# Four buffers for the late dense units, the expert scatter moved, and one pass taken out of a loop

### What is the reference?

```python
def trunk_layer(x, cond, p, router_w, router_bias, rope=None, ctx_k=None, ...):
    mod = (jnp.matmul(jax.nn.silu(cond), p['w_ada']) + p['b_ada'])[:, None, :]
    sh1, sc1, g1, sh2, sc2, g2 = jnp.split(mod, 6, axis=-1)
    h = rmsnorm(x, p['norm1']) * (1 + sc1) + sh1
    q, k, v, gq, gk, gv, gg, lr_f, lr_b, ga, gb = _split_proj(jnp.matmul(h, p['w_in']))
    ...
    o_attn = block_attention(q * HEAD_DIM ** -0.5, k_all, v_all)
    ...
    o_gla, s_f, s_b = bidirectional_gla(gq, gk, gv, la_f, la_b, s0_f, s0_b)
    ...
    merged = jax.nn.sigmoid(ga) * jnp.matmul(o_attn, p['w_pa']) + jax.nn.sigmoid(gb) * jnp.matmul(o_gla, p['w_pb'])
    x = x + g1 * jnp.matmul(merged, p['w_out'])
    h2 = rmsnorm(x, p['norm2']) * (1 + sc2) + sh2
    x = x + g2 * grouped_moe(h2, router_w, router_bias, p['w_gate'], p['w_up'], p['w_down'])

def grouped_moe(h, router_w, router_bias, w_gate, w_up, w_down):
    ...   # best group, top 2 inside it, gates per token and expert
    act = jax.nn.silu(jnp.einsum('nd,edf->nef', hf, w_gate)) * jnp.einsum('nd,edf->nef', hf, w_up)
    y = jnp.einsum('nef,efd->nd', act * gates[..., None].astype(act.dtype), w_down)
```

### What was edited?

In the fill list the pieces of w_ada now come first and the four of w_pa after them, each followed by an empty place. From the unit of w_pa on, the dense units of a layer use four of the six buffers in turn; the other two take the first two gate/up units of expert pair 0, loaded ahead of the dense unit four places after w_pa. `place_units` works out each unit's buffer, its load count there, and the unit that it must wait for. In the expert pairs the scatter of the pair before moves from between the two transposes to between the two gate/up halves, and VectorE adds the scattered pair before it activates the next. TensorE's first pass is written out ahead of the loop, and the number of passes is read after it.

```diff
--- before.py
+++ after.py
@@ -138,11 +138,8 @@
     ada = [("ada", a) for a in range(ADA)]
     pa = [("pa", m) for m in range(4)]
 
-    if l + 1 < LAYERS:
-        return gates + [ada[8], HOLE, pa[0], HOLE, pa[1], HOLE, ada[9], HOLE, pa[2], HOLE, pa[3], HOLE, ada[10], HOLE,
-                        ada[11]]
-    return gates + [ada[6], HOLE, pa[0], HOLE, pa[1], HOLE, ada[7], HOLE, pa[2], HOLE, pa[3], HOLE, ada[8], HOLE,
-                    ada[9]]
+    units = [ada[a] for a in (range(VECTOR_ADA[-1] + 1, ADA) if l + 1 < LAYERS else range(6, ADA - 2))]
+    return gates + [slot for unit in units + pa for slot in (unit, HOLE)]
 
 
 def early_units(l):
@@ -179,35 +176,61 @@
     return 2 * l + n + 2
 
 
-def dense_order():
-
-    out = [(0, "ada", a) for a in FIRST_ADA[:2]] + HALVED + [(0, "ada", a) for a in FIRST_ADA[2:]]
-    for l in range(LAYERS):
-        out += [(l, "ada", a) for a in early_units(l)]
-        if l == 0:
-            out.append((l, "ada", VECTOR_ADA[0]))
-        for n in range(len(IN_UNITS)):
-            if (l, "in", n) not in HALVED:
-                out.append((l, "in", n))
-            if l == 0 and n == 2:
-                out.append((l, "ada", VECTOR_ADA[1]))
-        for kind, n in fill_list(l):
-            if kind == "ada" or (kind, n) == ("pa", 0):
-                out.append((l, kind, n))
-            elif kind == "gate" and n % 2 == 0:
-                out.append((l, "gates", n // 2))
-                if l == 0 and n in (0, 2):
-                    out.append((l, "ada", VECTOR_ADA[2 + n // 2]))
-        out += [(ll, "ada", a) for ll, a in front(l)[:1]] + [(l, "pb", 0)] + [(ll, "ada", a) for ll, a in front(l)[1:]]
-        out += [(l, "out", 0), (l, "out", 1)] + [(ll, "ada", a) for ll, a in tail(l)]
+def layer_units(l):
+
+    out = [] if l else [(0, "ada", a) for a in FIRST_ADA[:2]] + HALVED + [(0, "ada", a) for a in FIRST_ADA[2:]]
+    out += [(l, "ada", a) for a in early_units(l)]
+    if l == 0:
+        out.append((l, "ada", VECTOR_ADA[0]))
+    for n in range(len(IN_UNITS)):
+        if (l, "in", n) not in HALVED:
+            out.append((l, "in", n))
+        if l == 0 and n == 2:
+            out.append((l, "ada", VECTOR_ADA[1]))
+    for kind, n in fill_list(l):
+        if kind == "ada" or (kind, n) == ("pa", 0):
+            out.append((l, kind, n))
+        elif kind == "gate" and n % 2 == 0:
+            out.append((l, "gates", n // 2))
+            if l == 0 and n in (0, 2):
+                out.append((l, "ada", VECTOR_ADA[2 + n // 2]))
+    out += [(ll, "ada", a) for ll, a in front(l)[:1]] + [(l, "pb", 0)] + [(ll, "ada", a) for ll, a in front(l)[1:]]
+    out += [(l, "out", 0), (l, "out", 1)] + [(ll, "ada", a) for ll, a in tail(l)]
     return out
 
 
-ORDER = dense_order()
+ORDER = [key for l in range(LAYERS) for key in layer_units(l)]
 PLACE = {key: n for n, key in enumerate(ORDER)}
 HALVES_IN = 16 * len(HALVED)
 
-BEFORE = [max(PLACE[(l, "out", 1)], *(PLACE[(ll, "ada", a)] for ll, a in window(l))) + 1 for l in range(LAYERS)]
+
+AHEAD = 2
+NARROW = RING - AHEAD
+
+
+def place_units():
+
+    slot, turn, prior, expert_slot = [], [], [], []
+    last, loads = [None] * RING, [0] * RING
+    cycle = list(range(RING))
+    for l in range(LAYERS):
+        units = layer_units(l)
+        wide = units.index((l, "pa", 0))
+        for j in range(len(units)):
+            at = cycle[(j if j < wide else wide + (j - wide) % NARROW) % RING]
+            slot.append(at)
+            prior.append(last[at])
+            turn.append(loads[at] + 1)
+            last[at], loads[at] = len(slot) - 1, loads[at] + 1
+        ahead = [cycle[(wide + NARROW + i) % RING] for i in range(AHEAD)]
+        cycle = ahead + slot[-NARROW:]
+        expert_slot.append(cycle)
+    return slot, turn, prior, expert_slot
+
+
+SLOT, TURN, PRIOR, EXPERT_SLOT = place_units()
+FIRST = [sum(len(layer_units(ll)) for ll in range(l)) for l in range(LAYERS + 1)]
+AHEAD_AT = [PLACE[(l, "pa", 0)] + NARROW for l in range(LAYERS)]
 
 
 def build(nc, xT, consts, params, lparams, w_ada, w_in, w_pa, w_pb, w_out, w_gu, w_down,
@@ -395,7 +418,7 @@
             n = PLACE[key]
             kts = 4 if key[1] in ("pa", "pb") else KT
             w = IN_UNITS[key[2]][1] if key[1] == "in" else UNIT // kts
-            return ring[:, n % RING, 0:kts * w].rearrange("p (k n) -> p k n", k=kts), n
+            return ring[:, SLOT[n], 0:kts * w].rearrange("p (k n) -> p k n", k=kts), n
 
 
 
@@ -403,7 +426,7 @@
         def expert_space(l, u, in_more):
             if in_more and u in MORE:
                 return (more[:, 0, :], more[:, 1, :], mixer[:, NT:NT + UNIT])[u]
-            return ring[:, (BEFORE[l] + u) % RING, :]
+            return ring[:, EXPERT_SLOT[l][u], :]
 
         def gu_unit(l, kh, e, in_more):
             return expert_space(l, 2 * kh + e, in_more).rearrange("p (c j k n) -> p c j k n", c=2, j=2, k=KH // 2)
@@ -453,6 +476,14 @@
                 for part in range(2):
                     expert_part(l, MORE_PAIR, u, part, more_full[l][u], True)
 
+            def first_expert(l, u):
+
+                unit_before = max(n for n in range(FIRST[l], FIRST[l + 1])
+                                  if SLOT[n] == EXPERT_SLOT[l][u] and (u >= AHEAD or n < AHEAD_AT[l]))
+                sp.wait_ge(*used(unit_before))
+                for part in range(2):
+                    expert_part(l, 0, u, part, moe_full[l][u])
+
             def expert_use(l, q):
 
                 rows = [(m_rows[l], q * 3 + i) for i in (-1, 0, 1)]
@@ -470,35 +501,35 @@
 
             n = 0
             for l in range(LAYERS):
-                while n < BEFORE[l]:
-                    if n >= RING:
-
-                        sp.wait_ge(*used(n - RING))
+                while n < FIRST[l + 1]:
+                    if n == AHEAD_AT[l]:
+                        for u in range(AHEAD):
+                            first_expert(l, u)
+                    if PRIOR[n] is not None:
+
+                        sp.wait_ge(*used(PRIOR[n]))
                     if ORDER[n] == (l, "gates", 0):
                         if l:
                             sp.wait_ge(m_hg[l - 1], passes * (4 * PAIRS) + 5)
                         sp.dma_start(cst[:, C_LATE:CW], consts[:, C_LATE:CW]).then_inc(in_late, 16)
-                    if l and n - BEFORE[l - 1] < RING:
-
-                        sp.wait_ge(*expert_use(l - 1, passes * PAIRS)[n - BEFORE[l - 1]][1])
+                    if l and n - FIRST[l] < RING:
+
+                        sp.wait_ge(*expert_use(l - 1, passes * PAIRS)[EXPERT_SLOT[l - 1].index(SLOT[n])][1])
                     def load(key, cols, full):
                         flat = unit(key)[0].rearrange("p k n -> p (k n)")
                         sp.dma_start(flat[:, cols], unit_src(key)[:, cols]).then_inc(full, 16)
 
-                    load(ORDER[n], slice(0, UNIT // 2) if ORDER[n] in HALVED else slice(None), dense_full[n % RING])
+                    load(ORDER[n], slice(0, UNIT // 2) if ORDER[n] in HALVED else slice(None), dense_full[SLOT[n]])
                     n += 1
                     if n == RING:
                         for key in HALVED:
                             load(key, slice(UNIT // 2, UNIT), in_late)
 
-                for u in range(RING):
-                    sp.wait_ge(*used(n - RING + u))
-                    for part in range(2):
-                        expert_part(l, 0, u, part, moe_full[l][u])
-                    if u == 1:
-                        sp.wait_ge(merged, 4 * (l + 1))
-                        more_unit(l, 0)
-                        more_unit(l, 2)
+                sp.wait_ge(merged, 4 * (l + 1))
+                more_unit(l, 0)
+                more_unit(l, 2)
+                for u in range(AHEAD, RING):
+                    first_expert(l, u)
                 sp.wait_ge(ssum, 2 * l + 2)
                 more_unit(l, 1)
                 with sp.Fori(1, MORE_PAIR) as pr:
@@ -528,7 +559,7 @@
             def full(*key):
 
                 w, n = unit(key)
-                pe.wait_ge(dense_full[n % RING], 16 * (n // RING + 1))
+                pe.wait_ge(dense_full[SLOT[n]], 16 * TURN[n])
                 return w
 
             def ada_a(l, a):
@@ -954,7 +985,6 @@
                     mm.then_inc(m_rowmm[l], 1)
                 pe.wait_ge(ada_mod, ada_before_experts(l) + len(pre + post))
                 pe.wait_ge(routed, l + 1)
-                passes = pe.snap(pe.value_load(npass[0:1, l:l + 1], min_val=1, max_val=4))
 
                 for s_ in (m_gwt[l], m_rows[l], *m_gu[l], m_at[l], *m_dn[l], m_scat[l]):
                     pe.sem_inc(s_, 1)
@@ -1028,6 +1058,8 @@
                                     mm.then_inc(m_gu[l][half], 1)
                             if not (kh and part):
                                 mm.then_inc(m_rows[l], 1)
+                        if kh == 0 and not first:
+                            scatter(q - 1)
 
                     def down(k, n):
                         for e in range(2):
```

(19 more changed lines are left out.)

### What does the profiler show before the change?

The page is one execution under the profiler, slowest core; times in us unless marked ns, Lnnn a source line. Parts: engine busy times, 40 slices in busy tenths (PEclk is TensorE's granted clock), DMA queues, the critical chain, the costliest instruction groups (busy, mean ns, idle before and its releaser), DMA issues.

```text
span 1015.1 us, 13671 instructions
## 1 busy us (share of the span) xinstructions
PE 965.7 (95%) x4910; PEld 566.2 (56%) x4910; DVE 383.4 (38%) x1011; ACT 237.9 (23%) x521; POOL 99.9 (10%) x85
## 2 busy tenths in 40 slices
PE   9999999989989999999899999999899899999997
PEld 3458876767845443443344688777686444344333
DVE  4098513782261222222351421248635222222134
ACT  2213223520023222221140312343201222222121
POOL 0000004631100000000000000066310000000000
PEclk9999999999999999999999999999999999999999
DMA  9999462156999999999997524240877999989993
GB/s 391 383 397 410 181 247 97 72 235 243 403 367 407 410 422 363 424 421 423 426 425 323 223 94 157 83 167 1 343 287 285 401 402 423 423 363 422 421 422 124
DMA packets 37378, 317.48 MB, mean 313 GB/s; under 512 B 4280, under 2 KB 4432, under 8 KB 5328
## 3 DMA queue, kind: packets, MB, share of 16 engines
q1 hardware_dynamic: 36144, 311.28, 75.1%
q0 software_dynamic: 1184, 5.53, 1.3%
HBM read 314.93 MB, written 1.86 MB: 312 GB/s over the span
## 4 chain that ended last, share of the span: by engine, by line
PE 77%; DMA 13%; DVE 4%; ACT 3%; issue 1%; SPq 0%; ACTq 0%; DVEq 0%
PE ps L1023 18%; DMA ring<-w_gu 12%; PE ps L563 11%; PE ps L1035 7%; PE ps L717 7%; PE ps L912 5%; PE ps L981 3%; PE ps L898 3%; PE ps L735 3%; PE ps L830 2%; PE ps L576 2%; PE ps L996 1%; DMA ring<-w_ada 1%; PE ps L673 1%; PE ps L543 1%
## 5 line engine op out<-in xcount | busy, mean ns | idle before, releaser
L1023 PE MATMUL ps<-ring,tmq 128*64 128x512 f32 x928 | 214.1, 602 | 17.2 <-DMA ring<-w_gu 13.7
L1023 PEld LDWEIGHTS ps<-ring,tmq 128*64 128x64 f32 x928 | 68.2, 138 | 143.6 <-issue 126.1
L563 PE MATMUL ps<-more,ring 128*128 128x256 f32 x512 | 114.3, 381 | 0.5 <-ACT more L1092 0.5
L1035 PE MATMUL ps<-ring,tmq 128*64 128x512 f32 x512 | 113.8, 596 | 0.0
L563 PEld LDWEIGHTS ps<-more,ring 128*128 128x128 f32 x512 | 96.1, 190 | 15.5 <-issue 2.5
L1856 DVE TENSOR_TENSOR tmq<-tmq,ps 128x256 f32<-128x256 f32 x32 | 13.5, 422 | 206.5 <-ACT tmq L1347 206.5
L1092 ACT ACTIVATE tmq<-ps 128x256 f32<-128x256 f32 (+3 forms) x124 | 55.6, 462 | 149.0 <-PE ps L717 62.8
L1035 PEld LDWEIGHTS ps<-ring,tmq 128*64 128x64 f32 x512 | 35.2, 137 | 65.7 <-issue 62.1
L717 PE MATMUL ps<-ring,more 128*128 128x512 f32 (+1 forms) x192 | 69.9, 523 | 0.0
L1867 DVE SCALAR_TENSOR_TENSOR x<-ps,mod,x 128x128 f32<-128x128 f32 x256 | 67.6, 342 | 1.9 <-PE ps L981 1.9
L1347 ACT ACTIVATE tmq<-ps 128x256 f32<-128x256 f32 x32 | 12.3, 384 | 226.6 <-PE ps L1023 226.6
(11 more groups left out here) (256 smaller groups left out, 1036.0 us busy)
## 6 DMA issues: line engine op xcount, KB each, us to landing
ring<-w_gu SPq DMA_DIRECT2D x116, 1024.0 KB, 14.3
ring<-w_down SPq DMA_DIRECT2D x64, 1024.0 KB, 12.4
ring<-w_ada SPq DMA_DIRECT2D x24, 2048.0 KB, 10.9
ring<-w_in SPq DMA_DIRECT2D x14, 2048.0 KB, 17.1
ring<-w_out SPq DMA_DIRECT2D x4, 2048.0 KB, 11.1
more<-w_gu SPq DMA_DIRECT2D x8, 1024.0 KB, 14.1
cst<-consts SPq DMA_DIRECT2D x2, 2080.0 KB, 15.8
ring<-w_in SPq DMA_DIRECT2D x4, 1024.0 KB, 24.1
```

Of the source, the lines that this page charges most:

```text
L563: mm = pe.matmul(ps[:, 5, i * NT:(i + 1) * NT], w[:, k, m * P:(m + 1) * P], h[:, k, :], start=k == 0, stop=k == KT - 1)
L1023: mm = pe.matmul(ps[r:r + SLOTS, half, :].rearrange("p (j n) -> p j n", j=2), hg[:, k, e, 0:SLOTS], gu_unit(l, kh, e, in_more)[:, part, :, ...
L1035: mm = pe.matmul(ps[r:r + SLOTS, 2 + n, :], at_[:, k, r:r + SLOTS], down_unit(l, k // 2)[:, e, k % 2, n * 512:(n + 1) * 512], start=k == 0 ...
```

### How long did it take before?

| | before |
|---|---|
| time, median of 3 runs | 1016.75 us (1015.66 to 1017.27) |
| profiled execution: its time, its span | 1016.9 us, 1015.1 us |
| granted TensorE clock, mean | 0.994 |
| TensorE busy | 965.7 us (95%) |
| gate/up matmuls (L1023), busy; idle before them | 214.1 us; 17.2 us, of it 13.7 behind the loads of w_gu |
| down matmuls (L1035), scatter matmuls (L981), busy | 113.8 us, 58.6 us |
| chain of waits, by engine | PE 77%, DMA 13%, DVE 4%, ACT 3% |
| weights from HBM | 314.93 MB, 312 GB/s over the span |

### Faster or slower?

The kernel now needs 2.9% more time.

The changed kernel takes 1048.89 us (median of 4 runs, 1048.66 to 1049.62), the kernel before 1017.01 us beside it. The ratio is 1.0294, with a 95% interval of 1.0266 to 1.0323: slower by 31.9 us. The profiled span is 1046.9 us, 31.8 more than before.

A forecast was written before the change was run, and what follows sets the result against it. In the expert pairs TensorE and the weight stream were taken to bound the time almost equally. The terms, 2 x (3 + 0.8 - 1.1) + 0.5, some 6 us slower, gave a forecast of 1021.5 us, between 1011 and 1028.

The forecast's parts named there:

- The scatter's place: Expert pairs: scatter moved between the gate/up halves leaves TensorE standing about 1.3 us in seven pairs, 9 us in a layer.
- The waits that the scatter was to fill: Expert pairs: scatter fills at most 7.5 us idle per layer; DMA stands some 3 us more; 3 us net loss.
- Between the layers: Step between the layers: the pass-count read and the skipped branch come back once, at about 0.5 us.
- The read ahead of the experts: Ahead of the first gate/up: reading the pass count later removes 1.08 us of issue, 1.1 us per layer in the sum.
- The early load of two expert units: Weight loads: they only trade places with the last two dense units, bringing no bytes forward; given nothing.
- The fill list: Linear attention: last two turns 1.6 us longer each, two early ones about 1.2 us shorter each; 0.8 us more per layer.

### Why was the prediction wrong?

The direction was forecast, slower, but 1021.5 us with 1028 at most; 1048.89 us were measured, against 1017.01 before. The main cause of the outcome is the scatter's new place in the expert pairs, which makes TensorE wait for VectorE and, longer, for one copy that ScalarE does late. With the scatter alone put back where it was (and VectorE's order with it), the changed kernel took 1023.65 us: 25.2 of the 31.9 us lost are gone.

- **The scatter's place: the step that failed.** The prediction let the moved scatter leave TensorE standing for "about 1.3 us" in each pair, the time until VectorE has the second activation half. (The times that it read, 341.68 less 340.54, give 1.14 us.) That wait came about as priced: 1.02 us idle, and a pair takes 1.55 us more than before when this wait alone is left. What the prediction left out is the next engine in line. ScalarE copies each transposed half of the activations for the down matmuls, and in its program the fetch of the next pair's rows, 3.46 us of issue and 2.21 us of copies, stands between the two copies. Before, the scatter ran on TensorE meanwhile and TensorE did not wait. Now down stops 1.44 us in the middle of each pair for a copy of 0.36 us. With that copy moved ahead of the fetch, and all else as changed, the pair fell from 28.56 to 26.91 us (25.36 before the change) and the kernel to 1028.11 us, 20.8 us less. The prediction followed the wait for VectorE and did not go on to ask what ScalarE does between the two copies, although 3.46 us of issue and 2.22 us of copies stand there in the timeline of the kernel before. The Trainium skill, in "PSUM — Partial Sum Buffer", section "Engine vs sequencer instructions", calls ScalarE's queue strict FIFO; the trace agrees, with a copy whose input was there at 343.55 starting at 348.16.
- **The waits that the scatter was to fill.** The prediction set 7.5 us of idle time per layer against the loss. That was right: the idle time ahead of gate/up fell from 17.2 to 1.7 us, both layers together. It also had the DMA engines stand some 3 us more per layer, since buffers are released later. They did stand more (a share of 0.75 around 390 us where it was 0.91), but TensorE waited for no load of expert weights any more, so this cost nothing. But the pairs got 3.2 us longer, seven times in each layer. At 28.56 us a pair TensorE no longer waits for expert weights at all, so all that the pairs lost beyond that idle time was paid in full: seven pairs took 188.1 and 186.8 us in the two layers before, and 200.0 in each after, 12 to 13 us a layer where the prediction had 3.
- **Between the layers.** This is a second, smaller term that failed. The prediction put the late read of the pass count and the skipped branch at "about 0.5 us". The step from the last scatter to the next layer got 7.9 us longer. TensorE stands 5.68 us after the last scatter, and the norm sums that open the next layer take 5.77 us instead of 3.75, at a granted clock of 0.63. With the read alone moved back ahead of the first pass, TensorE still stood 4.60 us; with neither read nor branch it did not stand at all. So about 1.1 us are the read and 4.6 the branch over the code that is not run, by one run of each. With the loop over passes and the early read put back, the kernel took 1043.51 us, 5.4 us less.
- **The read ahead of the experts.** The prediction took 1.1 us off each layer. Measured: the issue there fell from 1.08 to 0.14 us in the first layer and from 1.03 to 0.14 in the second. About right, but a bad trade for the 7.9 us.
- **The early load of two expert units.** The prediction gave it nothing, because six buffers hold six units in either order. That fits: with the new buffers and fill list alone the kernel took 1.0007 of the time before (0.9985 to 1.0029), and the wait for gate/up weights was 14.4 us against 13.7.
- **The fill list.** The prediction added 0.8 us per layer for the w_pa pieces at the end of the linear attention. The first layer's attention ends at 228.08 us in both traces; what the longer last turns cost, earlier turns gave back. In the second layer the same point comes 200.0 us after the start of the input projection in the kernel before and 199.9 us in the changed one. So the 0.8 us did not show.

### What carries over to other kernels?

Before work is moved from one place in an engine's order to another, list everything that its run time hides, on every engine in turn: here not only VectorE's half but also a copy that stood behind 5.7 us of other work in ScalarE's order. Where an engine waits in the middle of a stage, look at what the engine that it waits for did just before; putting one copy first there gave 20.8 us back. And look at what a branch at the end of a stage costs the next one: here the branch over a second copy of the pass, with the read behind the first pass, made the step between the layers 7.9 us longer, to save 0.9 us ahead of each layer's experts. The kernel with both repairs, ScalarE's copy first and the loop over passes put back, was not run; 1028.11 us less the 5.4 us makes about 1022.7 us, an estimate, which would still not be faster than before.

### What did the runs show of the hardware?

The stall at the skipped branch was not expected. While TensorE stands, from 527.7 to 533.4 us, the trace has one transfer of 16 KB on the instruction queue (columns: packets, MB, share of 16 engines):

```profile
q8 instruction: 1, 0.02, 1.1%
```

The kernel whose branch was taken out has none between 522 and 532 us, where its layers meet, and over the whole run it moves 32 such packets, as the kernel before does; the changed kernel moves 35. This holds for all kernels here: the four with the branch moved 35 or 36, the four without it 32. The Trainium skill, in "Runtime: NRT & Kernel Launch", section "Instruction fetch mechanics", says that a taken branch whose target lies outside the engine's current window of instructions forces a fetch of the target page before execution goes on. The traces agree: TensorE stands 5.68 us at a branch over code that is not run, and 4.60 us where the pass count is read earlier, with one such packet inside that time in either. Which engine's instructions the packet holds the trace does not say, and that the standing is the fetch and nothing else was not isolated.

The standing also cost clock. In the stretches of the changed kernel around the stall, the granted clock is the third figure from the end, ahead of the DMA share and GB/s:

```profile
527.00:533.00 6.00, 0.74 (x4) 0.31 (x2) 3.36 (x14) 1.26 (x2) 0.57 (x1) 0.81 0.97 407
533.00:539.20 6.20, 5.78 (x20) 4.51 (x24) 0.00 (x0) 0.00 (x0) 0.00 (x0) 0.63 0.32 132
539.20:544.00 4.80, 4.08 (x36) 1.17 (x36) 3.57 (x9) 2.56 (x6) 0.00 (x0) 1.00 0.44 133
```

From 1.00 ahead of them it falls to 0.81 while TensorE stands and to 0.63 in the 6.2 us after, a mixture of its two levels of 2.4 and 1.2 GHz, although TensorE is busy again by then; the norm sums there lose 2.0 us. In the next stretch it is back at 1.00. With the read moved back and the branch kept, TensorE stood 4.60 us and the norm sums took 5.86 us; with neither it did not stand, and they took 3.75.
